# Dealing the key angles over four rounds, moving the keys' first rows forward, splitting the expert sort, holding expert weights back in the tail, and a ring of eight for x1

**Profile.** The page is one execution under the profiler, slowest core; times in us unless marked ns, Lnnn a source line. Parts: engine busy times, 40 slices in busy tenths (PEclk is TensorE's granted clock), DMA queues, the critical chain, the costliest instruction groups (busy, mean ns, idle before and its releaser), DMA issues.

```text
span 1830.0 us, 40906 instructions; the slowest of 8 cores (1809.9 to 1830.0 us)
## 1 busy us (share of the span) xinstructions
PE 1413.7 (77%) x16216; PEld 824.2 (45%) x16216; DVE 1061.3 (58%) x1292; ACT 1057.4 (58%) x1542; POOL 553.4 (30%) x1382
## 2 busy tenths in 40 slices
PE   3478889996599866777787888998555764699984
PEld 1267778886355412223333444444233432455431
DVE  4234444433366458998999998886323446442244
ACT  3244555554477588999998999998412222133322
POOL 4422333311266444321222122335410000311155
PEclk9788999998799956889888999999777776799998
DMA  9732632221344100000000000111189982554365
GB/s 196 138 94 78 148 82 65 65 77 47 111 122 120 53 24 18 10 10 10 1 10 10 2 10 10 22 22 20 26 186 225 234 238 81 133 116 93 82 200 202
DMA packets 90551, 155.20 MB, mean 85 GB/s; under 512 B 44736, under 2 KB 55232, under 8 KB 89728
## 3 DMA queue, kind: packets, MB, share of 16 engines
q0 software_dynamic: 17072, 69.21, 18.1%
q1 hardware_dynamic: 73296, 83.38, 15.6%
HBM read 146.51 MB, written 35.91 MB: 100 GB/s over the span
## 4 chain that ended last, share of the span: by engine, by line
PE 45%; DVE 15%; ACT 11%; issue 9%; DMA 8%; POOL 6%; POOLq 0%; SPq 0%; ACTq 0%; DVEq 0%
DVE s_junk L1363 8%; PE bank L1865 7%; PE bank L1097 6%; PE bank L1216 5%; PE bank L792 5%; ACT s_Eb L1291 5%; DMA s_sgab<-sga_d 4%; PE bank L756 4%; PE bank L1220 3%; PE bank L1579 3%; DMA s_x1g<-x_d,s_idx 3%; PE bank L820 2%; ACT s_Ab L1287 2%; PE bank L720 2%; PE bank L476 1%
## 5 line engine op out<-in xcount | busy, mean ns | idle before, releaser
L1363 DVE TENSOR_SCALAR_CACHE_REDUCE s_junk<-s_sc,s_point 128x1280 uint8<-128x1280 f32 (+11 forms) x198 | 500.4, 2577 | 61.7 <-POOL s_point L1438 51.6
L1291 ACT ACTIVATE s_Eb<-bank 128x1024 bf16<-128x1024 f32 x272 | 278.5, 1030 | 54.8 <-PE bank L1220 37.7
L1287 ACT ACTIVATE s_Ab<-bank 128x1024 bf16<-128x1024 f32 (+1 forms) x288 | 277.5, 998 | 7.8 <-PE bank L1208 7.2
L1216 PE MATMUL bank<-s_Mb,s_ident 128*128 128x512 bf16 x544 | 181.1, 418 | 47.2 <-ACT s_Eb L1291 30.2
L1208 PE MATMUL bank<-s_kiT,s_qiTb 64*128 64x512 bf16 (+1 forms) x576 | 123.8, 428 | 57.3 <-ACT s_Ab L1287 35.6
L1436 POOL TENSOR_SCALAR s_flag<-s_cnt,s_Q2tab 128x1 f32<-128x1 f32 x198 | 63.4, 320 | 327.3 <-DVE s_junk L1363 325.8
L1579 PE MATMUL bank<-s_wo,s_mT 128*128 128x512 bf16 x256 | 85.4, 508 | 66.5 <-DVE s_mT L1658 66.5
L1220 PEld LDWEIGHTS bank<-s_qTb,s_KT 64*128 64x128 bf16 x2176 | 65.8, 99 | 132.9 <-issue 132.9
L1097 PE MATMUL bank<-s_wA,s_hTA 128*128 128x512 bf16 (+1 forms) x768 | 125.6, 321 | 0.0
L792 PE MATMUL bank<-s_hTB,s_wG 128*128 128x128 bf16 x2048 | 120.6, 220 | 0.1
L1247 PE MATMUL bank<-s_V,s_Eb 128*128 128x66 bf16 x2176 | 119.3, 198 | 1.3 <-ACT s_Osb L1306 0.8
(11 more groups left out here) (268 smaller groups left out, 2635.9 us busy)
## 6 DMA issues: line engine op xcount, KB each, us to landing
s_xt<-x_full SPq DMA_DIRECT2D x42, 512.0 KB, 4.3
s_gsh<-s_gT SPq DMA_DIRECT2D x256, 39.0 KB, 2.0
s_xob<-x_full SPq DMA_DIRECT2D x16, 512.0 KB, 12.9
s_Ua<-w_gate_up POOLq DMA_DIRECT2D x16, 512.0 KB, 13.0
s_Ub<-w_gate_up POOLq DMA_DIRECT2D x16, 512.0 KB, 16.3
x_d<-s_x1r SPq DMA_DIRECT2D x16, 512.0 KB, 16.2
s_W<-w_down POOLq DMA_DIRECT2D x16, 512.0 KB
s_wG<-w_gates POOLq DMA_DIRECT2D x1, 4096.0 KB, 35.4
```

The source lines that it names most:

```text
L1216: e.matmul(d[:, h, :].rearrange("p (a b) -> p a b", a=4), ident[:], Mb[:, kb, :].unsqueeze(1).to_broadcast([128, 4, 128]), start=True, sto ...
L1287: e.activation(Ab[n % 6][:, :, 0:W], pair(r)[:, :, 0:W], AF.Relu).then_inc(a_ring, 1)
L1291: e.activation(Eb[n % 3][:], pair(r), AF.Exp, scale=ATT_SCALE).then_inc(a_ring, 1)
L1363: e.tensor_scalar(junk[p][:, 0:L], scs[t][:, 0:L], pt[p][:], 0.0, ALU.is_ge, ALU.add, accum_out=cnt[p][:]).then_inc(v_cnt[p], 1)
```

**Starting point.**

| What | Value |
|---|---|
| Time, median of 3 runs | 1839.43 us (1838.09 to 1843.18) |
| Time of the profiled execution | 1831.32 us |
| Its span on the slowest core (core 3) | 1830.0 us; the others 1809.9 to 1828.5 |
| Mean granted TensorE clock of core 3 | 0.877 of full speed |
| Busy TensorE matmul | 1413.7 us (77%) |
| Busy VectorE | 1061.3 us (58%) |
| Busy ScalarE | 1057.4 us (58%) |
| Busy GpSimd | 553.4 us (30%) |
| Moved by DMA | 155.20 MB |

**Computes.**

```python
h = rms_norm(x, g_mix)
u_conv, q, k, v, qi, ki, wi, gc, ga = split(h @ w_in)     # q, k, qi, ki get rope
y_conv = conformer_conv(u_conv, w_dw, ...)                 # glu, causal depthwise conv of 31, layer norm, silu, w_out
y_attn = dsa_attention(q, k, v, qi, ki, wi) @ w_attn_out   # an indexer scores all keys, 256 are kept for each query
x = x + (sigmoid(gc) * y_conv + sigmoid(ga) * y_attn) @ w_o
h2 = rms_norm(x, g_ffn)
x = x + hier_moe(h2, ...)      # best of 4 groups, best 2 of its 4 experts; gated MLPs of width 256
return rms_norm(x, g_final)
```

**Modification.**

- The angles of the keys (the second set of `dve_angles`) were computed in one piece in round 12 of stage 1; they are dealt over rounds 12 to 15, and their sines come at the end of ScalarE's stage 1.
- The first four loads of key rows, the norms of the first two blocks and the transposes of the first one move from stage 2 into the end of stage 1. The squares and scalings stand on ScalarE between the Sqrt and the Silu of round 15.
- Some pairs of semaphores are merged. One of them makes the index scores of attention block t wait for the causal mask of t as well.
- In the tail the zero rows, `ksort` and `gfin` no longer go ahead of the first loads. GpSimd issues 8 pieces of expert weights over the 16 rounds and 8 more after `v_mT` 16, where it issued 24 over 12 rounds. The 12 pieces of down weights of experts 0 to 2 go between the gathers of h2 of blocks 4 to 15, in stage 5.
- The sort is split: places first (`Rm[:, :, 0]`, 19 columns), gates of the experts in a second set of 16 products of 76 columns. GpSimd issues the first four gathers of h2 while the gates are worked out.
- The ring of x1 rows has 8 buffers for 4; 4 gathers go ahead of the last weights and 3 more after the last gate-and-up product, and in the last loop each gather is for the block `b + 7`, where it was `b + 2`.

```diff
 def dve_angles(e, k, parts):
+    if 0 in parts:
+        if k == 0: ...
+        else:
+            e.wait_ge(p_qi, NS)
+        at_least(e, a_sin, 2 * k)
+        ...                       # 3 steps
+    if 1 in parts:
+        ...                       # 3 steps
+    if 2 in parts:
+        ...                       # 4 steps
+    if 3 in parts:
+        ...                       # 5 steps
@@ dve_own
-                if j == NS - K + 1:
-                    e.wait_ge(p_qi, NS)
-                    dve_angles(e, 1)
+                if j >= NS - 4:
+                    dve_angles(e, 1, (j - NS + 4,))
@@ sp_own
+            for u in range(NU, NU + 4):
+                load_unit(e, u, x_full[(u - NU) * 128:(u - NU + 1) * 128, :])
             mc_store(NS - 1)
@@ pe_own
+            e.wait_ge(a_gt, 4 * NS)
+            pe_turn(e, NU, 1, NU)
             out(NS - 1)
@@ act_own
+                if j == NS - 1:
+                    for u in (NU, NU + 1):
+                        x_ready(e, u)
+                        act_square(e, u, xt[u % 4][:])
+                    for u in (NU, NU + 1):
+                        act_scale(e, u, xt[u % 4][:])
+                    x_ready(e, NU + 2)
+                    act_square(e, NU + 2, xt[(NU + 2) % 4][:])
                 e.wait_ge(v_nrm, j + 1)
 ...
-                if j == NS - K + 2:
-                    act_angles(e, 1)
+            act_angles(e, 1)
@@ pool_tail
-            for n in range(24):
-                at_least(e, v_mT, n // 2)
-                if n < 16:
-                    pool_gu(e, n // 8, n // 2 % 4, n % 2)
-                else:
-                    pool_dn(e, n // 4 - 4, n % 4)
+            for n in range(16):
+                at_least(e, v_mT, min(2 * n, NS))
+                pool_gu(e, n // 8, n // 2 % 4, n % 2)
+            for k in range(4):
+                e.wait_ge(d_h2[k], 16 * (NS // 4))
+            e.wait_ge(d_zero, 32)
+            e.wait_ge(e_tp, NU2 + NS)
+            e.wait_ge(v_idx, 1)
+            for b in range(4):
+                gather_h2(e, b)
@@ pe_tail
+                i = e.matmul(bk[2][:, 0:NBL], eqm[:, j, :], Rm[:, j, 0, :], start=(j == 0), stop=(j == NS - 1))
+            i.then_inc(e_srt, 1)
+            e.wait_ge(v_Rm, 2)
+            for j in range(NS):
+                i = e.matmul(bk[3][:, 0:4 * NBL], eqm[:, j, :], Rm[:, j, 1:5, :].rearrange("p c b -> p (c b)"),
                              start=(j == 0), stop=(j == NS - 1))
             i.then_inc(e_srt, 1)
@@ pool_experts
+            for b in range(4, NBL):
+                at_least(e, e_hs, b - 3)
+                gather_h2(e, b)
+                if b < 16:
+                    pool_dn(e, b // 4 - 1, b % 4)
 ...
-            gather(0)
-            gather(1)
+            for b in range(4):
+                gather(b)
             for g in range(4):
                 pool_dn(e, 3, g)
+            e.wait_ge(e_gu, NI)
+            for b in range(4, NX1 - 1):
+                gather(b)
             for b in range(NBL):
 ...
                 if b:
                     scatter(b - 1)
-                if b + 2 < NBL:
-                    at_least(e, d_out[(b + 2) % 4], 16 * ((b + 2) // 4))
-                    gather(b + 2)
+                n = b + NX1 - 1
+                if n < NBL:
+                    at_least(e, d_out[n % NX1], 16 * (n // NX1))
+                    gather(n)
```

More of the change, by code:

```diff
@@ L77 @@
 NBL = 19
-NR = 2 * NBL
+NX1 = 8
 U8 = mybir.dt.uint8
@@ L380, in build_nc @@
         W.append(Area(nc, mid_end).take("W3", [128, 4 * 2048], BF16))
-        x1g = [Area(nc, mid_end + 32768 + 4096 * i).take("x1g%d" % i, [128, D], F32) for i in range(4)]
+        x1g = [Area(nc, mid_end + 32768 + 4096 * i).take("x1g%d" % i, [128, D], F32) for i in range(NX1)]
         d_con = sem("d_const")
@@ L391, in build_nc @@
         d_tail, d_br = sem("d_tail_weights"), sem("d_router_bias")
-        d_qs = [[sem("d_q_store%d%d" % (i, p)) for p in range(2)] for i in range(2)]
-        d_mcs = [sem("d_mc_store%d" % p) for p in range(2)]
-        d_sgs = [sem("d_sga_store%d" % p) for p in range(2)]
+        d_qs = [sem("d_q_store%d" % p) for p in range(2)]
+        d_gos = [sem("d_gates_store%d" % p) for p in range(2)]
         d_la = [sem("d_idx_load%d" % p) for p in range(2)]
         d_lb = [sem("d_q_load%d" % p) for p in range(2)]
-        d_cm = [sem("d_causal_load%d" % p) for p in range(2)]
         d_wao = sem("d_output_weights")
@@ L406, in build_nc @@
         d_hg = [sem("d_rows_by_pool%d" % i) for i in range(4)]
-        d_xg = [sem("d_x1_gather%d" % i) for i in range(4)]
-        d_out = [sem("d_out%d" % i) for i in range(4)]
+        d_xg = [sem("d_x1_gather%d" % i) for i in range(NX1)]
+        d_out = [sem("d_out%d" % i) for i in range(NX1)]
         v_step = sem("dve_steps")
@@ L483, in wide, with dve_angles @@
             return g[:].unsqueeze(2).to_broadcast([128, 8, n])
-        def dve_angles(e, k):
+        def dve_angles(e, k, parts):
             two_pi = float(2 * np.pi)
@@ L506, in dve_angles @@
[L506 to L520, removed]
+            if 0 in parts:
+                if k == 0:
+                    e.wait_ge(d_pos, 32)
+                    step(e.tensor_copy(ra["pf"][:], ra["pi"][:]))
+                else:
+                    e.wait_ge(p_qi, NS)
+                at_least(e, a_sin, 2 * k)
+                step(e.tensor_tensor(ang[:], ra["pf"][:, k::2].unsqueeze(2).to_broadcast([128, NS, 32]),
+                                     ra["iv"][:].unsqueeze(1).to_broadcast([128, NS, 32]), ALU.mult))
+                step(e.tensor_scalar(kf[:], ang[:], 1.0 / two_pi, None, ALU.mult))
+                step(e.tensor_copy(ki[:], kf[:]))
@@ new lines, in dve_angles @@
+            if 1 in parts:
+                step(e.tensor_copy(kf[:], ki[:]))
+                step(e.scalar_tensor_tensor(tmp[:], kf[:], -C1, ang[:], ALU.mult, ALU.add))
+                step(e.scalar_tensor_tensor(tmp[:], kf[:], -C2, tmp[:], ALU.mult, ALU.add))
+            if 2 in parts:
+                step(e.tensor_scalar(kf[:], tmp[:], float(np.pi), -two_pi, ALU.is_gt, ALU.mult))
+                step(e.tensor_tensor(tmp[:], tmp[:], kf[:], ALU.add))
+                step(e.tensor_scalar(kf[:], tmp[:], -float(np.pi), two_pi, ALU.is_lt, ALU.mult))
+                step(e.tensor_tensor(tmp[:], tmp[:], kf[:], ALU.add))
@@ new lines, in dve_angles @@
+            if 3 in parts:
+                e.tensor_scalar(tmp[:], tmp[:], -3.1415925, 3.1415925, ALU.max, ALU.min).then_inc(v_ang, 1)
+                e.wait_ge(v_ang, 2 * k + 1)
+                step(e.tensor_scalar(ang[:], tmp[:], float(0.5 * np.pi), None, ALU.add))
+                step(e.tensor_scalar(kf[:], ang[:], float(np.pi), -two_pi, ALU.is_gt, ALU.mult))
+                step(e.tensor_tensor(ang[:], ang[:], kf[:], ALU.add))
+                e.tensor_scalar(ang[:], ang[:], -3.1415925, 3.1415925, ALU.max, ALU.min).then_inc(v_ang, 1)
+                e.wait_ge(v_ang, 2 * k + 2)
@@ L645, in pool_own @@
                     e.dma_start(out=wA[:].rearrange("p k c -> p (k c)"), in_=w_key_d).then_inc(d_wA, 16)
+            pool_norm_scale(e, NU)
+            pool_norm_scale(e, NU + 1)
             pool_own.n = v.n
@@ L658, in q_store @@
                 e.wait_ge(a_qst, 2 * j + 1)
-                e.dma_start(out=qT_d[j], in_=qT_s[p][:]).then_inc(d_qs[0][p], 16)
+                e.dma_start(out=qT_d[j], in_=qT_s[p][:]).then_inc(d_qs[p], 16)
                 e.wait_ge(a_qst, 2 * j + 2)
-                e.dma_start(out=qiT_d[j], in_=qiT_s[p][:]).then_inc(d_qs[1][p], 16)
+                e.dma_start(out=qiT_d[j], in_=qiT_s[p][:]).then_inc(d_qs[p], 16)
             def shift(j):
@@ L675, in mc_store @@
                 e.wait_ge(v_mc, 2 * j + 2)
-                e.dma_start(out=mc_d[j], in_=mc_s[j % 2][:].rearrange("p a b -> p (a b)")).then_inc(d_mcs[j % 2], 16)
+                e.dma_start(out=mc_d[j], in_=mc_s[j % 2][:].rearrange("p a b -> p (a b)")).then_inc(d_gos[j % 2], 16)
             for s in range(K - 1):
@@ L697, in sp_own @@
                 e.wait_ge(a_gt, 4 * j + 4)
-                e.dma_start(out=sga_d[j], in_=sga_s[j % 2][:].rearrange("p a b -> p (a b)")).then_inc(d_sgs[j % 2], 16)
+                e.dma_start(out=sga_d[j], in_=sga_s[j % 2][:].rearrange("p a b -> p (a b)")).then_inc(d_gos[j % 2], 16)
                 if j + 2 < NS:
                     shift(j + 2)
+            for u in range(NU, NU + 4):
+                load_unit(e, u, x_full[(u - NU) * 128:(u - NU + 1) * 128, :])
             mc_store(NS - 1)
             for p in range(2):
-                for s_ in (d_qs[0][p], d_qs[1][p], d_mcs[p], d_sgs[p]):
-                    e.wait_ge(s_, 16 * (NS // 2))
+                for s_ in (d_qs[p], d_gos[p]):
+                    e.wait_ge(s_, 32 * (NS // 2))
         def pe_own(e):
@@ L875, in keep_q @@
                     e.wait_ge(e_tq, 2 * j + q + 1)
-                    at_least(e, d_qs[q][p], 16 * (j // 2))
```

(87 more changed lines are left out.)

67 lines of the change are left out of this document (12 added, 55 removed).

**Predicted.** The prediction took a chain of waits to bound the kernel, in the tail loads queued behind weight pieces. Its terms, 9 + 26 + 6 + 17 - 8 = 50 us, took 1839 to 1789, rounded to 1790, range 1770 to 1812.

**Outcome.** Run time went down by 0.57%.

The changed kernel took 1824.37 us (median of 12 runs, 1819.97 to 1829.48), the kernel before 1837.51 us in the 12 runs beside it. The ratio is 0.9943, with a 95% interval of 0.9923 to 0.9963: faster by 0.57%, some 10 us, where 50 were forecast. The ratio leaves out one slow execution of the kernel before (1899 us) and is not the quotient of the two medians, which would be 0.9928, or 13 us.

A forecast was written before the change was run, and what follows sets the result against it.

The forecast's parts named there:

- The tail: 15 rounds of the tail: with 8 weight pieces instead of 24, all rounds run at 10.2 us, 153 us, 26 off.
- The first round's loads: Start of the tail: these loads no longer queue behind the zero rows, 6 us off.
- The last loop: Blocks 1 to 11 wait for the scatter just issued, near 6 us a block; last 7 faster; counted 0.
- The sort and the start of the experts: Last mT to first transposes of sorted rows, 59.4 us before: 17 us off, as 8 plus 9.
- a narrower product: Places in the sort: fewer VectorE steps and a narrower product, 8 us off.
- the first gathers: After the places: they run while the gates are worked out, with no down weights beside them, 9 us off.
- The first expert pass: 12 down pieces alternate with h2 gathers: 3.3 us of DMA against 2.2 us of TensorE a block, costing 8 us.
- The end of stage 1: Last gates to keys' first product: 6 us off, though moved ScalarE work delays the last Silu by some 4.
- The angles: Late rounds of stage 1: about 3 us of them fall behind the last round's VectorE work.
- three things that were named as able to turn the change into a loss: Pieces starve the first pass, scatter waits add 2 us a block, denser tail's lower clock: 1845 us; slower 0.02.
- The denser tail: Tail rounds: might be granted a lower clock, one of three conditions named for 1845 us.

**Why the forecast had the direction right and the size wrong.**

The forecast was 1790 us between 1770 and 1812; measured were 1824.37, ratio 0.9943. The main cause of the outcome: holding the expert weights back shortened the 15 rounds of the tail from 176.9 to 155.3 us, and the gain of 22 us was mostly given back by the last loop's new wait and the starved first expert pass (7.3 and 7.9 us), while two expected gains, at the end of stage 1 and in the sort, hardly came. With the weights back in the tail alone the kernel took 1830.46 us, ratio 1.0018: no gain is left. With the gathers of the last loop one block nearer alone it took 1787.92 us, ratio 0.977. Below, mT is the mixed block that VectorE hands to TensorE in each round of the tail, mc the gated convolution branch that each round of stage 1 stores; stretches are means of the eight cores.

- **The tail, forecast -26 us, measured -21.6.** Right in mechanism. The rounds without weights beside them were read as 10.2 us each, and from the third on they run at 10.25 now. The forecast took the 178.8 us of the slowest core; the mean of the cores was 176.9, and the last 2 to 3 us are the first two rounds, which take up to 12.6. The first round's loads without the zero rows ahead gave 4.3 us of the 6 forecast: from the end of the attention to the first mT it was 12.6 us and is 8.4, while keys and attention together kept their 840 us.
- **The last loop, forecast 0, measured +7.3.** The wait was foreseen (the gather of block b + 7 waits for the scatter of b - 1, issued just before), and its price was too low: near 6 us a block against 6.8 measured over the first 11 blocks, while the kernel before took 5.05 there and not 5.3. The last 7 are faster, as forecast: 21.2 us for 33.2. The term that was mis-sized is the scatter. It was taken at 3.8 us from issue to landing, from a loop where its issue took about 1.1 us of GpSimd; here the issue takes 2.07 us and the landing 4.5 (medians of the changed kernel). The cost of the wait as such is larger than its difference from before: without it the loop takes 79.7 us from the first down product to the last scatter, with it 106.4. The ring of eight was worth 19 us against the 99.1 of before, and the distance of the gather turned that into a loss.
- **The sort and the start of the experts, forecast -17, measured -0.8.** Three errors. The row at 1581.72 us was read as the first transposes of sorted rows; it is a later block's, waiting for its gather behind four down pieces (`s_W`). The chain of the kernel before has them:

```profile
1565.38 2.26 POOL s_W L1501 x4
...
1567.91 13.76 DMA s_hb<-h_d,s_idx
...
1581.72 1.03 PE bank L1852 x8
```

  Its timeline on the same core has the first block kept from 1566.8 us on:

```profile
1566.75 2.35 DVE L1930 TENSOR_TENSOR s_h2s<-bank,s_gffn 128x1024 bf16<-128x1024 bf16 x2 [6.48 <-PE bank L1852]
```

  So this stretch had been 44.5 us and not 59.4, and the down pieces' cost lay in the first pass. Second, a narrower product was to be shorter. It isn't: the 16 products in float take 7.0 us with 19 columns and 7.1 with 95, and the second set costs another 7.1. The lines by form have it, three of the changed kernel and one of the kernel before (mean ns of one record after the comma):

```profile
L1634 PE MATMUL bank<-s_Rm,s_eqm 128*128 128x76 f32 x32 | 7.1, 423 | 3.9 <-DVE s_Rm L1802 3.9
L1630 PE MATMUL bank<-s_Rm,s_eqm 128*128 128x19 f32 x32 | 7.0, 381 | 7.3 <-DVE s_Rm L1772 7.3
L1630 PEld LDWEIGHTS bank<-s_Rm,s_eqm 128*128 128x128 f32 x32 | 6.9, 332 | 7.4 <-DVE s_Rm L1772 7.4
...
L1610 PE MATMUL bank<-s_Rm,s_eqm 128*128 128x95 f32 x32 | 7.1, 424 | 13.7 <-DVE s_Rm L1766 13.7
```

  The weight loads, 332 ns each and overlapping, are busy for 6.9 us of each set whatever its columns; that they set the time is argued from that. Third, the first gathers were to run under the gates' steps for nothing; but the experts' stage starts at a meeting of all engines, and that now stands behind both four gathers on GpSimd and the second set of products. The first gather starts 6.6 us earlier after the last mT (31.8 us for 38.4), and the first sorted block comes 6.3 us later after it (11.4 for 5.1). With the sort joined again alone, and the gathers still ahead of the meeting, the stretch took 50.8 us against 45.8 in the change and 46.6 before: the split by itself saves 5.0 us, and the gathers ahead of the meeting cost 4.2 of them again.
- **The first expert pass, forecast +8, measured +7.9.** Right in size for all four passes together, for partly the wrong reason, so luck has a part in it: 3.3 us for each of 12 blocks against 2.2 would have made 13 us and not 8, and the kernel before had four down pieces in this pass too. The two sizes themselves held, 3.2 us a block with the pieces and 2.3 without. With no pieces between the gathers the pass needs 41.8 us, before it needed 50.6, in the change 57.5. Moved behind the third pass's weights, the 12 pieces made TensorE wait 23.4 us for the fourth's, and the kernel took 1819.90 us.
- **The end of stage 1, forecast -6, measured -1.5.** The step that failed is that the moved work delays the last Silu by 4 us. It delays it, as read from the last mc, by 9: the x load is issued only behind the store of the last gates and lands 6.0 us later on core 2, and ScalarE, which works in order, does two squares, two scalings and a third square before the Silu. Last gates to last mc went from 9.3 us to 18.1, last mc to the keys' first product from 14.7 to 4.4. With the first rows back in stage 2 alone the kernel took 1815.13 us, ratio 0.992, and the two stretches together differ by 1.2 us.
- **The angles, forecast -3 us; the first row of the stages says +4.7.** The clock of some cores hides it: from 100 to 200 and from 200 to 300 us TensorE was granted 0.78 and 0.83 on core 2 and 0.92 and 0.95 on core 6, with the same program. Up to the gates of round 12 the change is 7.2 us later than before, nearly all of it on the four cores of die 0 (412.4 us, against 399.8 on the others and 398.9 before); from there to the last gates, where the angles are, it takes 59.9 us for 62.4, and 59.2 to 60.0 in the five other kernels with dealt angles. That is 2.5 us, of which some 1.7 remain on cores with the same clock (0.89). No kernel had the angles back alone.

The two terms whose size held (tail, first pass) were to make -18 and made -14; those that failed were to bring -23 between them and brought +5 (sort -0.8, end of stage 1 -1.5, last loop +7.3). Of the three things that were named as able to turn the change into a loss, two came: the pieces starved the first pass, and the scatter waits stretched the first 11 blocks of the last loop by 1.8 us each. The denser tail was not granted a lower clock: 0.80 to 0.84 from 1340 to 1500 us, against 0.76 to 0.81 before.

**What to carry to other kernels.**

In a ring of n buffers whose scatter and gather stand on one queue, ask for the buffer of a transfer that was issued at least a block earlier: one block less of reach took the last loop from 106.4 us to 79.7. Work moved across a meeting of engines is worth only what it leaves out of the chain; look at what it now stands ahead of on its in-order engine, and at what the meeting now stands behind. And before a row is used as the start of a stage, check that it is the first of its line.

**What was not expected of the hardware.**

The issue of an indirect scatter or gather took GpSimd twice as long whenever VectorE had started an operation with two inputs in SBUF just before. The timeline of the changed kernel in the last loop, with the norm's last product (L1975, inputs x1g and gfin) started just before the scatter:

```profile
1751.98 1.28 DVE L1975 SCALAR_TENSOR_TENSOR s_x1g<-s_x1g,s_frs,s_gfin 128x1024 f32<-128x1024 f32 x1 [4.32 <-POOL s_frs L1855]
1752.14 2.08 POOL L1826 DMA_INDIRECT out<-s_x1g,s_idxo  x1 [0.19 <-issue]
1753.18 1.28 DVE L1983 TENSOR_TENSOR s_x1g<-bank,s_x1g 128x512 f32<-128x512 f32 x2
```

and that of the kernel before, where the same product (L1947 there) started a microsecond after the scatter's end:

```profile
1768.14 1.08 POOL L1796 DMA_INDIRECT out<-s_x1g,s_idxo  x1 [0.19 <-issue]
1769.28 1.29 DVE L1955 TENSOR_TENSOR s_x1g<-bank,s_x1g 128x512 f32<-128x512 f32 x2 [2.23 <-DMA s_x1g<-x_d,s_idx]
1769.49 0.97 POOL L1788 DMA_INDIRECT s_x1g<-x_d,s_idx  x1 [0.27 <-issue]
1770.48 1.28 DVE L1947 SCALAR_TENSOR_TENSOR s_x1g<-s_x1g,s_frs,s_gfin 128x1024 f32<-128x1024 f32 x1
```

The scatter's mean went from 1117 ns over 19 to 1959 ns. The same shows in the sort of the changed kernel: of its first four gathers of h2 (1.08, 2.08, 0.95 and 0.94 us) the slow one starts 0.2 us after VectorE began to build the gates' operand from two inputs in SBUF (L1802, 1.43 us). With the sort joined again no such operation stands beside that gather, and it takes 0.99 us:

```profile
1541.00 0.99 POOL L1510 DMA_INDIRECT s_hb<-h_d,s_idx  x1 [0.30 <-issue]
```

The seven traces hold 3192 such issues. 848 of them take 1.79 to 2.13 us, and in every one of these VectorE was in an operation of over 1 us with two inputs in SBUF, begun before the issue and at least 0.4 us from its end. In none of the other 2344, of 0.93 to 1.23 us, was it, though 448 of them start beside an operation with an input in PSUM. This agrees with the Trainium skill, "GPSIMD Engine Reference", section "Specifications", which says that GpSimd shares its SBUF interfaces with VectorE and meets contention when VectorE has two SBUF inputs. No run was made to move the two apart and change nothing else, so what the longer issues cost the last loop stays open.

The float products of the sort took 332 ns for each weight load of 128 columns and two records a product (x32 for 16), at a granted clock of 0.50, the level of 1.2 GHz. The weight loads in bf16 of the tail take 151 ns at that level, and 98 at full clock. By the Trainium skill, "FP8 and Floating Point Precision", section "TensorE Precision Notes", a true FP32 product needs four passes through the array; the traces show the longer loads, and not how many passes are behind a record.

TensorE of some cores was held at 0.81 of its full clock for 154 to 161 us of stage 1 in all, which is neither of the levels of 1.2 and 2.4 GHz (0.50 and 1.00) between which the others changed. Core 2 and then core 6 of the changed kernel (stretch, us, busy TensorE, granted clock, DMA share, GB/s):

```profile
172.00:272.00 100.00, 92.07 (x1491) 0.81 0.40 99
...
172.00:272.00 100.00, 86.83 (x1580) 0.97 0.45 109
```

Here it was the four cores of die 0, in the profile of the joined sort only cores 4 and 5, and in the other five profiles none. It was worth 12 us at the last gates. It does not look like an exception either: in each of the 12 executions of the changed kernel the slowest core has a mean granted clock of 0.871 to 0.880 over its span, where others of the same execution have 0.889 or more. Of the nine executions of the joined sort below 1840 us, the three in which no core is below 0.88 took 1814 to 1817 us, and the six in which one or more cores are at 0.867 to 0.874 took 1827 to 1834. Such a difference is as large as the whole gain of the change. How much of it stands in the 1837.51 us of the kernel before is not on record, and what brings it on is open.
